# Moving the experts' weight slots to six different bytes modulo 256

## The diff under test

A high slot's row becomes 4 floats (16 bytes) longer and a low slot's row 20 floats (80 bytes) longer. Counted from the first high slot, which stays on the byte modulo 256 of the inputs `xh` and `xl`, the high slots begin at 0, 16 and 32 and the low slots at 48, 128 and 208. The reserved region grows by 288 bytes; `hh` is lined up again behind it, and one buffer of the second block, `xg`, moves up by 384 bytes.

```diff
 RAW, RING, SPLIT_AHEAD = 4, 3, 2
+HI_PAD, LO_PAD = 4, 20
...
-        raw, wh, wl = life["ahead"] = (place(nc, "pe_raw", 0, [P, RAW, D]), place(nc, "pe_wh", RAW * D, [P, RING, D], F32R),
-                                       place(nc, "pe_wl", (RAW + RING) * D, [P, RING, D], F32R))
-        s.sb("ahead", [P, (RAW + 2 * RING) * D])
+        raw, wh, wl = life["ahead"] = (place(nc, "pe_raw", 0, [P, RAW, D]),
+                                       place(nc, "pe_wh", RAW * D, [P, RING, D + HI_PAD], F32R)[:, :, 0:D],
+                                       place(nc, "pe_wl", RAW * D + RING * (D + HI_PAD), [P, RING, D + LO_PAD],
+                                             F32R)[:, :, 0:D])
+        s.sb("ahead", [P, RAW * D + RING * (2 * D + HI_PAD + LO_PAD)])
...
         raw, wh, wl = life["ahead"]
-        s.sb("ahead", [P, (RAW + 2 * RING) * D])
+        s.sb("ahead", [P, RAW * D + RING * (2 * D + HI_PAD + LO_PAD)])
...
-        xg = over("xg", B + 22592, [P, NT, D])
+        xg = over("xg", B + 22688, [P, NT, D])
```

## The computation

```python
def block(xi):                                   # peer_ffn, per block of tokens
    q = (xi @ w_q).reshape(n, 8, 2, 128)
    s = jnp.einsum('nhpc,hpkc->nhpk', q, sub_keys)
    ...                                          # two top-16 choices -> idx, gate
    act = jax.nn.gelu(jnp.einsum('nd,nhkd->nhk', xi, u[idx]), approximate=False)
    return jnp.einsum('nhk,nhkd->nd', gate * act, v[idx])
```

## Baseline

| | before |
|---|---|
| time, median of two runs | 2585.23 us |
| span of the profiled execution | 2588.5 us |
| TensorE busy, matmuls | 2552.3 us (99%) |
| TensorE busy, weight loads | 2113.8 us (82%) |
| VectorE busy | 1525.7 us (59%) |
| ScalarE busy | 933.0 us (36%) |
| GpSimd busy | 1025.2 us (40%) |
| chain that ended last | PE 84% |

### Its profile

The page is one execution under the profiler, slowest core; times in us unless marked ns, Lnnn a source line. Parts: engine busy times, 40 slices in busy tenths (PEclk is TensorE's granted clock), DMA queues, the critical chain, the costliest instruction groups (busy, mean ns, idle before and its releaser), DMA issues.

```text
span 2588.5 us, 33928 instructions
## 1 busy us (share of the span) xinstructions
PE 2552.3 (99%) x12655; PEld 2113.8 (82%) x12655; DVE 1525.7 (59%) x3280; ACT 933.0 (36%) x1522; POOL 1025.2 (40%) x683
## 2 busy tenths in 40 slices
PE   9999999999999999999999999999999999999998
PEld 7887788888888888888888888877977788788887
DVE  4236549997788322226888888843974445433323
ACT  4225533333344322223333333443334442422222
POOL 4321103488888888406777777110360000000000
PEclk9998999999999999999999999999999999999999
DMA  4210357555666766559999999833332134233322
GB/s 156 77 33 33 99 187 231 176 123 147 135 167 155 200 145 143 147 182 322 371 370 371 365 371 371 297 101 82 85 90 63 42 90 137 84 97 98 98 98 74
DMA packets 330947, 427.89 MB, mean 165 GB/s; under 512 B 58720, under 2 KB 246912, under 8 KB 330272
## 3 DMA queue, kind: packets, MB, share of 16 engines
q1 hardware_dynamic: 271392, 358.39, 42.7%
q0 software_dynamic: 59392, 67.34, 10.6%
HBM read 362.59 MB, written 63.05 MB: 164 GB/s over the span
## 4 chain that ended last, share of the span: by engine, by line
PE 84%; ACT 1%; DVE 1%; issue 1%; DMA 0%; ACTq 0%; SPq 0%; DVEq 0%
PE bank L209 27%; PE bank L213 27%; PE bank L212 26%; PE bank L1876 1%; PE bank L2710 1%; PE bank L2685 1%; PE bank L1859 1%; PE bank L2668 0%; PE bank L2708 0%; PE bank L2698 0%; PE bank L563 0%; ACT s_wh L2417 0%; PE bank L2720 0%; ACT s_junk L2500 0%; PE bank L2696 0%
## 5 line engine op out<-in xcount | busy, mean ns | idle before, releaser
L1918 DVE TENSOR_TENSOR pe_wl<-pe_raw,pe_wh 128x1024 fp32r<-128x1024 f32 x270 | 351.5, 1303 | 368.1 <-ACT pe_wh L1774 367.8
L1704 POOL DMA_INDIRECT scratch_sums<-pe_pick,pe_cell_u x256 | 430.4, 1681 | 77.7 <-issue 77.3
L209 PE MATMUL bank<-pe_xh,pe_wh 128*128 128x512 f32 x1152 | 452.9, 393 | 1.1 <-DVE pe_xl L540 1.0
L213 PE MATMUL bank<-pe_xh,pe_wl 128*128 128x512 f32 x1152 | 448.6, 389 | 0.0
L212 PE MATMUL bank<-pe_xl,pe_wh 128*128 128x512 f32 x1152 | 448.5, 389 | 0.0
L1774 ACT ACTIVATE pe_wh<-pe_raw 128x1024 fp32r<-128x1024 f32 x270 | 285.8, 1058 | 304.3 <-PE bank L213 304.3
L2772 DVE TENSOR_TENSOR s_wl<-s_raw,s_wh 128x1024 fp32r<-128x1024 f32 x143 | 179.5, 1257 | 269.1 <-ACT s_wh L2417 267.6
L213 PE MATMUL bank<-pe_wh,pe_hl 128*128 128x512 f32 x768 | 298.8, 389 | 0.0
L209 PE MATMUL bank<-pe_wh,pe_hh 128*128 128x512 f32 x768 | 298.8, 389 | 0.0
L212 PE MATMUL bank<-pe_wl,pe_hh 128*128 128x512 f32 x768 | 298.8, 389 | 0.0
L213 PEld LDWEIGHTS bank<-pe_xh,pe_wl 128*128 128x128 f32 x1152 | 216.2, 188 | 45.7
(11 more groups left out here) (470 smaller groups left out, 4631.2 us busy)
## 6 DMA issues: line engine op xcount, KB each, us to landing
pe_raw<-in_peer_u SPq DMA_DIRECT2D x128, 512.0 KB, 4.1
pe_raw<-in_peer_v SPq DMA_DIRECT2D x128, 512.0 KB, 6.3
scratch_hidden<-pe_a_out SPq DMA_DIRECT2D x128, 256.0 KB, 2.2
pe_a_in<-scratch_hidden SPq DMA_DIRECT2D x128, 192.0 KB, 5.8
s_raw<-in_w_in SPq DMA_DIRECT2D x48, 512.0 KB, 3.8
s_raw<-in_w_gate_up SPq DMA_DIRECT2D x44, 512.0 KB, 3.9
scratch_sums<-pp_zeros SPq DMA_DIRECT2D x16, 1024.0 KB, 6.2
pe_added_gate<-scratch_sums SPq DMA_DIRECT2D x32, 512.0 KB, 8.7
```

What stands on the lines that cost most here:

```text
L209: first = pe.matmul(out, lhs[0], rhs[0], start=start, stop=False, skip_group_check=skip)
L213: return pe.matmul(out, lhs[1], rhs[0], start=False, stop=stop, skip_group_check=skip)
L1704: pool.indirect_dma_start(cells, bass.IndirectOffsetOnAxis(ap=cell_u[:, t, at:at + 1], axis=0), pick[:, t, 2, at:at + 1], None, compute_op ...
L1918: dve.tensor_tensor(wl[:, i % RING, :], raw[:, i % RAW, :], wh[:, i % RING, :].bitcast(F32), ALU.subtract).then_inc(S["w_lo"], 1)
```

## A guess before measuring

The prediction took TensorE to bound the experts' stage. About 6 ns on each of 4,480 matmuls, 27 us, on top of 2,585 us gave a forecast of 2,612 us, between 2,583 and 2,668.

## Measured

Slower: a run takes 1.2% more time than it did.

The changed kernel takes 2615.26 us (2614.99 to 2615.54), against 2585.23 us before: 30.0 us more, a ratio of 1.0117 with a 95% interval of 1.0101 to 1.0134. The forecast was 2,612 us. The profiled execution has a span of 2613.6 us (before: 2588.5 us).

What follows compares the result with a forecast made beforehand.

Steps and rivals of the forecast that it cites:

- TensorE is the bound and every nanosecond counts: Experts' stage: 5,760 matmuls run back to back on TensorE; each added nanosecond per matmul costs the kernel 4.5 us.
- The hint from the projection, 230.0 ns: First projection, rows at several bytes modulo 256: 12 starts at 230.0 ns each, 3.3 ns more than on one byte.
- The prediction's other side: Rival, no loss: TensorE fetches weights ahead whatever their byte, the projection's 230.0 ns come from its ring; time stays 2,585 us.
- The count, 2/9 untouched: Experts' stage: the high slot staying at 0 serves two of three matmuls of every third item; 4,480 matmuls read different bytes.
- The price of 6 ns, doubled by judgement: Experts' stage: about 6 ns for each of 4,480 matmuls, nearly twice the projection's 3.3 ns, 27 us in all.
- 15 us: Experts' stage: the projection's price of 3.3 ns, undoubled, on 4,480 matmuls.
- some offsets are no multiple of 32: Weight slots: three offsets are no multiple of 32 bytes, one reason given for about 6 ns instead of 3.3.
- The other engines: ACT's and VectorE's passes over shifted slots (1,058 and 1,303 ns) could lengthen, hidden unless the pass grows by 40%.

## Looking back

### Why the prediction was right

**The main cause.** The change lost 30.0 us of 2585 (2615.26 us, ratio 1.0117) because TensorE's matmuls of 512 columns start 226.7 ns apart when the stationary and the moving operand begin at the same byte modulo 256 (a multiple of 32 in both), and on average 231.9 ns apart (second stage) or 233.4 (first stage, 228.4 before, with small work between) when the weight slots lie at six distances. 5,760 matmuls run back to back, and the two stages grew by 17.3 and 12.0 us; the rest of the kernel took 899.0 us after them, 899.1 before. Three measurements show that the distance between the operands brings the loss, and not the slots' own place, their rows or another engine: moving weights, tokens and hidden values together by 64 bytes gave 2586.5 us (ratio 1.0003); moving only the hidden values of the second stage by 64 bytes, with every weight slot where it was, gave 2600.9 us, with the whole loss in that stage (522.0 to 537.4 us); and bare matmuls without any other engine or DMA showed the same 231 to 233 ns for the change's own placements.

**TensorE is the bound and every nanosecond counts.** Right. The prediction put every added nanosecond of a matmul on the path. No new wait came up, and the clock was full in the stages in both traces.

**The hint from the projection, 230.0 ns.** The number served, its reading was wrong. The matmuls of the first projection start 230.0 ns apart, and the prediction took the 3.3 ns above 226.7 for the price of rows that begin at several bytes with no distance within a product. The addresses in the compiled program say something else: three of each 15 matmuls there, those of the tile that begins with the meta tokens, have their stationary operand 64 bytes from the weights. The timeline of the kernel before shows what follows them:

```profile
168.90 0.39 PE L213 MATMUL bank<-p_w_hi,p_xl 128*128 128x512 f32 x1
169.12 0.39 PE L209 MATMUL bank<-p_w_hi,p_xh 128*128 128x512 f32 x1
169.35 0.39 PE L212 MATMUL bank<-p_w_lo,p_xh 128*128 128x512 f32 x1
169.58 0.39 PE L213 MATMUL bank<-p_w_hi,p_xl 128*128 128x512 f32 x1
...
170.04 0.39 PE L212 MATMUL bank<-p_w_lo,p_xh 128*128 128x512 f32 x1
170.27 0.40 PE L213 MATMUL bank<-p_w_hi,p_xl 128*128 128x512 f32 x1
170.50 0.40 PE L209 MATMUL bank<-p_w_hi,p_xh 128*128 128x512 f32 x1
170.74 0.39 PE L212 MATMUL bank<-p_w_lo,p_xh 128*128 128x512 f32 x1
```

The three that start at 169.12, 169.35 and 169.58 are the displaced ones; behind them the matmuls at distance 0 take 229, 233 and 236 ns to the next start in the rows from 170.04 on, and only some ten matmuls later they are back at 226. Bare matmuls show the same sequence: at distance 0, straight after matmuls with both operands 16 bytes further, the intervals were 232, 233, 236, 224, 231, 235, 229, 232, 232 and then 226 and 227 ns; the projection has 229, 233, 236, 224, 231, 236, 228, 233, 231 and then 226 twice. So what the projection showed was matmuls at distance 0 on their way back after a disturbance, there the three displaced ones. The prediction's other side was that this number came from the projection's ring of slots and not from addresses. The bare matmuls have no ring and show the sequence all the same; no run moved the projection's own buffers.

**The count, 2/9 untouched.** Wrong as a count of those that pay. The prediction let a matmul pay only for its own distance and counted 4,480 of them. The traces show the others slower as well: in the second stage the items whose high slot lies at 0, with two of three matmuls at distance 0, take 231.8 ns like the rest, and the two kinds at distance 0 take 231.6 and 232.9 ns to the next start. Spread over all 5,760 the loss is 5.1 ns each (29.3 us); counted over 4,480 it would be 6.5. With the high slots alone displaced the kernel lost 16 us and with the low ones alone 23, together 39 and not 30 (37.4 against 29.3 by the stages in the traces); among bare matmuls one displaced in 24 cost 20 ns, three in a row 33.

**The price of 6 ns, doubled by judgement.** That 4,480 times 6 ns, 27 us, came so near the 30.0 was in part luck. The price was the projection's 3.3 ns, a row that was misread, nearly doubled by judgement; as it stood it would have given 15 us, half of what was lost. The size was right for an average: constant displacements cost between 0 and 10 ns a matmul, by distance, by which operand, and by what ran before. The reason given for more than 3.3 ns was in part right, that weights and inputs no longer share their byte; the other part, that some offsets are no multiple of 32, isn't borne out: 32 and 64 bytes cost as much as 16 or 48 (233.3 ns each for the stationary operand, once disturbed). Nor did the low slots have the bytes named, 48, 128 and 208: the allocator had put them at 64, 144 and 224, so two offsets and not three are off the multiples of 32. With their start corrected to 48, 128 and 208 the kernel took 2614.5 us, so it didn't matter.

**The other engines.** The prediction said that longer passes of VectorE and ScalarE over the shifted slots would stay hidden. They didn't get longer: VectorE's pass went from 1,303 to 1,304 ns and ScalarE's from 1,058 to 1,060.

**The stationary side takes part.** The Trainium skill's page "TensorE: Matmul & The Clock Gate", section "Step-by-step: what each phase is for", says that TensorE has two independent read ports and that loading the next tile's weights takes no read bandwidth from the running matmul. The measurement differs in so far as the two operands' places don't leave each other alone: with 128 stationary columns the rate went from 226.7 to 233.3 ns by moving the stationary operand alone by 64 bytes, and with 64 columns, of four distances tried, the one at 226.7 was 208 and not 0. The measurement decides. The gap between matmuls of 512 columns that the same page of the Trainium skill gives in its section "Wait — 56ns, not 53.3ns?", 215.7 ns, was not reached either: 226.7 ns was the lowest lasting rate of any 128 x 512 case here, all with fp32r operands and a weight load of their own. The Trainium skill's page "SBUF — State Buffer", section "Operand start alignment", says of its rule that it is about legality and not speed; these runs add the speed for the operands of matmuls: 226.7 ns at the same byte and 236.7 with the moving operand 4 bytes further.

**What stays open.** Why distance 0 comes back to 226.7 ns and the others settle elsewhere isn't shown: the runs show a phase that lasts from matmul to matmul, that depends on both operands' bytes and on the number of stationary columns, but not what in the engine holds it. Open too is what sets the rate of an execution: with all slots at 64 bytes one program had its second stage at 233.3 ns in one execution and at 228.9 in another. No placement of 128 x 512 matmuls ran faster than the kernel before, so there was no better version of the two stages to run.
